# Each stage's moving rows at a start of its own modulo 256 bytes

### What is the reference?

```python
for l in range(DEPTH):                                   # DEPTH = 2
    g = norm_g[l]
    h = h + 0.5 * rmsnorm(swiglu(rmsnorm(h, g[0]), ffn_w_in[l, 0], ffn_w_out[l, 0]), g[1])
    hn = rmsnorm(h, g[2])
    u_pool, q, k, v, gate_pool, gate_attn = jnp.split(hn @ w_in[l], SPLITS, axis=-1)
    y_pool = pool_mixer(u_pool, pool_w_grp[l], pool_scale[l], w_pool_proj[l])
    y_attn = swa_attention(q, k, v, sinks[l]) @ w_attn_proj[l]
    merged = jax.nn.sigmoid(gate_pool) * y_pool + jax.nn.sigmoid(gate_attn) * y_attn
    h = h + rmsnorm(merged @ w_o[l], g[3])
    h = h + 0.5 * rmsnorm(swiglu(rmsnorm(h, g[4]), ffn_w_in[l, 1], ffn_w_out[l, 1]), g[5])
return h[:, N_META:]

def swiglu(x, w_in, w_out):
    gate, up = jnp.split(x @ w_in, 2, axis=-1)
    return (jax.nn.silu(gate) * up) @ w_out
```

### What was edited?

The two tiles x_hi, x_lo and the two tiles hid_hi, hid_lo keep their place, their row length and all their writers, readers and waits. Within the 48 spare elements of each row the data now begins at a shift that depends on the layer and the stage. A shift of 8 elements is 32 bytes, and the base is 64 modulo 256. A pair gives the shifts of the high and the low tile; in layer 1 some pairs differ by 4 elements, 16 bytes. Three places stay as they were: x for the mixer's input in layer 1, the stationary hid at the end, and the rows used by the early products. The same arithmetic is done.

```diff
--- before.py
+++ after.py
@@ -69,6 +69,8 @@
 EARLY_OLD, EARLY_OUT = 2, 5
 LINE, START = 256, 64
 ROW = -(-T * 4 // LINE) * LINE // 4
+X_SHIFT = (((8, 8), (24, 24), (32, 32), (40, 40)), ((8, 12), (0, 0), (16, 20), (40, 44)))
+HID_SHIFT = (((16, 16), (48, 48)), ((0, 4), (0, 0)))
 O_ROW, Z_ROW = T + 8, T + 4
 O_SHIFT = 4
@@ -187,8 +189,8 @@
         w_lo = sb("w_lo", [P, RING, KD * UW], F32R)
         h = sb("h", [P, KD, T])
         sb("to_start", [P, ((START - nc.sbuf_base) % LINE + LINE) // 4])
-        x_hi = sb("x_hi", [P, KD, ROW], F32R)[:, :, 0:T]
-        x_lo = sb("x_lo", [P, KD, ROW], F32R)[:, :, 0:T]
+        x_hi_rows = sb("x_hi", [P, KD, ROW], F32R)
+        x_lo_rows = sb("x_lo", [P, KD, ROW], F32R)
         y = sb("y", [P, KD, T])
         sq = sb("sq", [P, 2, T])
         acc = sb("acc", [P, T])
@@ -264,7 +266,7 @@
             return placed
 
         ffn_placed, mix_placed = place(ffn_items), place(mix_items)
-        hid_hi, hid_lo = (ffn_placed[name][0][:, :, 0:T] for name in ("hid_hi", "hid_lo"))
+        hid_hi_rows, hid_lo_rows = (ffn_placed[name][0] for name in ("hid_hi", "hid_lo"))
         gate_r, silu, up_r, hid_f = (ffn_placed[name][0] for name in ("gate_r", "silu", "up_r", "hid_f"))
         kT, v_tok, v_meta, v_pair, gates, pool_u = (mix_placed[name][0] for name in (
             "kT", "v_tok", "v_meta", "v_pair", "gates", "pool_u"))
@@ -407,9 +409,17 @@
 
         def early_operand(n, which, at):
 
-            hi, lo = (o_hi, o_lo) if n == 1 else (x_hi, x_lo)
+            hi, lo = (o_hi, o_lo) if n == 1 else (x_hi_rows[:, :, 0:T], x_lo_rows[:, :, 0:T])
             slot = (EARLY_OLD, EARLY_OUT)[which] + at
             return hi[:, slot, :], lo[:, slot, :]
+
+        def x_of(l, stage):
+
+            return [rows[:, :, at:at + T] for rows, at in zip((x_hi_rows, x_lo_rows), X_SHIFT[l][stage])]
+
+        def hid_of(l, f):
+
+            return [rows[:, :, at:at + T] for rows, at in zip((hid_hi_rows, hid_lo_rows), HID_SHIFT[l][f])]
 
         block = ctx.enter_context(nc.Block())
@@ -577,6 +587,7 @@
 
             def deep_three(u, l, q, x_at, starts, banks):
 
+                x_hi, x_lo = x_of(l, {0: 0, 2: 1, 4: 3}[q])
                 for n in range(3):
                     unit_split(u + n, l)
                 cut = first_columns(l * NORMS + q - 1)
@@ -619,6 +630,8 @@
                             last.then_inc(first_done if c % 2 == 0 else unit_done, 1)
 
             def first_three():
+
+                x_hi, x_lo = x_of(0, 0)
 
                 def product(c, k, low_weights, operand, start=False, stop=False):
                     return pe.matmul(bank[OPEN_BANKS[c]][:, 0:T], weights(c // 2, k, c % 2)[low_weights], operand[:, k, :],
@@ -734,6 +748,8 @@
                 pe.wait_ge(xhi_ready, l * 4 * KD + n + 1)
 
             def ffn(f, l, t0=0):
+                x_hi, x_lo = x_of(l, 3 * f)
+                hid_hi, hid_lo = hid_of(l, f)
                 u0, tile0 = U_FFN_IN[f], T_FFN_IN[f]
                 in_turn = (((4, 5), FFN_LAG), ((2, 3), 4), ((0, 1), FFN_LAG), ((2, 3), 4))
                 if l + f == 0:
@@ -789,6 +805,7 @@
 
             def end_out(l):
 
+                hid_hi, hid_lo = hid_of(l, 1)
                 u0 = U_FFN_OUT[1]
                 for n in range(2):
                     banks = END_BANKS[n]
@@ -910,7 +927,7 @@
 
             def after_kv(l, t0):
 
-
+                x_hi, x_lo = x_of(l, 1)
 
                 for n in range(1, 4):
@@ -964,6 +981,7 @@
                 for m in range(4):
                     b = 2 * (m % 2)
                     unit(U_AP + m, l, T_AP + 2 * m, (b, b + 1), 4, KD, o_hi, o_lo, t0=t0)
+                x_hi, x_lo = x_of(l, 2)
                 deep_pair(U_WO, l, x_hi, x_lo, lambda k: x_tile(2 * KD + k, l), t=T_WO, t0=t0)
                 unit(U_WO + 2, l, T_WO + 4, (0, 1), 4, KD, x_hi, x_lo, t0=t0)
                 unit_split(U_WO + 3, l)
@@ -1031,7 +1049,8 @@
                 act.wait_ge(post_var_done, n // 2 + 1)
                 act.activation(root[:, 0:3], post_var[:, 0:3], ACT.Sqrt).then_inc(root_done, 1)
 
-            def x_high(columns, h_before, k):
+            def x_high(n, columns, h_before, k):
+                x_hi, _ = x_of(n // NORMS, {0: 0, 2: 1, 4: 3}[n % NORMS])
                 act.wait_ge(h_ready, h_before + k + 1)
                 act.activation(x_hi[:, k, :], h[:, k, :], ACT.Copy, scale=columns[:, k:k + 1]).then_inc(xhi_ready, 1)
@@ -1054,7 +1073,7 @@
                 for k in range(1, KD):
                     if k == EARLY_OLD:
                         act.wait_ge(early_done, n // 2)
-                    x_high(columns, h_before, k)
+                    x_high(n, columns, h_before, k)
                     if k == EARLY_OUT:
                         act.activation(y[:, 0, :], bank[EARLY_BANKS[n // 2 % 3 - 1][1]][:, 0:T], ACT.Copy).then_inc(early_taken, 1)
                     if k in NEXT_SPLIT_AT:
@@ -1194,6 +1213,7 @@
                 act.activation(gates[:, m, :], gates[:, m, :], ACT.Tanh, scale=0.5).then_inc(tanh_done, 1)
 
             def merge_hi(m, l):
+                x_hi, _ = x_of(l, 2)
                 act.wait_ge(merged, l * KD + m + 1)
                 act.activation(x_hi[:, m, :], gates[:, m, :], ACT.Copy, scale=0.5).then_inc(xhi_ready, 1)
@@ -1202,6 +1222,7 @@
 
             def first_operand(k):
 
+                x_hi, _ = x_of(0, 0)
                 act.activation(x_hi[:, k, :], h[:, k, :], ACT.Copy, scale=g_all[:, k:k + 1]).then_inc(xhi_ready, 1)
 
             def first_square(k):
@@ -1411,6 +1432,7 @@
 
             def x_low(at, columns, k):
 
+                x_hi, x_lo = x_of(*divmod(at // KD, 4))
                 dve.wait_ge(xhi_ready, at + k + 1)
                 dve.scalar_tensor_tensor(out=x_lo[:, k, :], in0=h[:, k, :], scalar=columns[:, k:k + 1],
                                          in1=x_hi[:, k, :].bitcast(F32), op0=ALU.mult, op1=ALU.subtract
@@ -1441,6 +1463,7 @@
 
 
                 spread = small[:, S_BC:S_BC + T]
+                x_hi, _ = x_of(*divmod(at // KD, 4))
 
                 def normed(k, first=0, end=T):
                     dve.scalar_tensor_tensor(out=tmp[:, k % 2, first:end], in0=y[:, k, first:end],
```

### Where does the old version spend its time?

How to read it: one execution, slowest core, us unless ns; L and a number is a source line. 1 busy time by engine, 2 the same in 40 slices (tenths; PEclk the granted TensorE clock), 3 DMA queues, 4 the chain that set the end, 5 groups by cost and what they waited for, 6 DMA issues and landing times.

```text
span 1172.8 us, 23880 instructions
## 1 busy us (share of the span) xinstructions
PE 1163.3 (99%) x9269; PEld 1136.1 (97%) x9269; DVE 733.0 (62%) x1145; ACT 554.8 (47%) x818; POOL 430.8 (37%) x486
## 2 busy tenths in 40 slices
PE   9999999999999999999999999999999999999997
PEld 8999999999999999999999999999999999999986
DVE  7655546968666965544586555459676769755542
ACT  7433335637554653333454333356375556533441
POOL 1945500007211286551109555000082122955500
PEclk9999999999999999999999999999999999999999
DMA  9754458372365365535646543573723744654550
GB/s 295 257 179 156 147 179 233 123 232 72 91 190 170 108 216 179 170 121 196 205 134 216 179 157 133 189 226 109 247 82 93 213 145 144 216 179 161 189 170 36
DMA packets 197934, 197.58 MB, mean 168 GB/s; under 512 B 4448, under 2 KB 191200, under 8 KB 197856
## 3 DMA queue, kind: packets, MB, share of 16 engines
q1 hardware_dynamic: 197712, 196.44, 52.4%
q10 hardware_dynamic: 144, 0.05, 0.0%
HBM read 195.43 MB, written 1.05 MB: 168 GB/s over the span
## 4 chain that ended last, share of the span: by engine, by line
PE 92%; issue 3%; DVE 2%; ACT 1%; POOL 0%; DMA 0%; SPq 0%; DVEq 0%; ACTq 0%; POOLq 0%
PE bank L553 27%; PE bank L554 27%; PE bank L555 27%; PE bank L811 2%; PE bank L809 2%; PE bank L810 2%; DVE w_lo L1326 1%; PE bank L898 1%; PE bank L893 1%; PE bank L852 1%; PE bank L588 1%; PE bank L587 1%; PE bank L863 1%; PE bank L615 0%; PE bank L855 0%
## 5 line engine op out<-in xcount | busy, mean ns | idle before, releaser
L553 PE MATMUL bank<-x_hi,w_hi 128*128 128x272 f32 (+1 forms) x1991 | 573.8, 288 | 0.8 <-DVE w_lo L1732 0.8
L554 PE MATMUL bank<-x_lo,w_hi 128*128 128x272 f32 (+1 forms) x1991 | 568.4, 285 | 0.0
L555 PE MATMUL bank<-x_hi,w_lo 128*128 128x272 f32 (+1 forms) x1991 | 568.3, 285 | 0.0
L1009 ACT ACTIVATE w_hi<-raw 128x2048 fp32r<-128x2048 f32 (+3 forms) x201 | 339.0, 1693 | 401.7 <-PE bank L555 388.9
L1326 DVE TENSOR_TENSOR w_lo<-raw,w_hi 128x2048 fp32r<-128x2048 f32 (+3 forms) x203 | 420.3, 2076 | 143.2 <-ACT w_hi L1009 142.9
L553 PEld LDWEIGHTS bank<-x_hi,w_hi 128*128 128x128 f32 x1991 | 377.1, 189 | 1.9 <-issue 0.7
L554 PEld LDWEIGHTS bank<-x_lo,w_hi 128*128 128x128 f32 x1991 | 377.2, 189 | 0.3
L555 PEld LDWEIGHTS bank<-x_hi,w_lo 128*128 128x128 f32 x1991 | 377.1, 189 | 0.0
L1943 POOL TENSOR_TENSOR hid_hi<-silu,up_r 128x272 f32 x88 | 142.5, 1619 | 149.8 <-DVE up_r L1520 144.3
L555 PE MATMUL bank<-hid_hi,w_lo 128*128 128x272 f32 x528 | 151.3, 287 | 0.0
L553 PE MATMUL bank<-hid_hi,w_hi 128*128 128x272 f32 x528 | 151.3, 286 | 0.0
(11 more groups left out here) (219 smaller groups left out, 1323.5 us busy)
## 6 DMA issues: line engine op xcount, KB each, us to landing
raw<-in_ffn_w_in SPq DMA_DIRECT2D x84, 1024.0 KB, 5.0
raw<-in_w_in SPq DMA_DIRECT2D x24, 1024.0 KB, 5.6
raw<-in_ffn_w_out SPq DMA_DIRECT2D x24, 768.0 KB, 4.2
raw<-in_ffn_w_out SPq DMA_DIRECT2D x24, 640.0 KB, 3.9
raw<-in_ffn_w_out SPq DMA_DIRECT2D x10, 1024.0 KB, 5.0
raw<-in_w_in SPq DMA_DIRECT2D x16, 512.0 KB, 5.2
raw<-in_w_attn_proj SPq DMA_DIRECT2D x32, 256.0 KB, 4.3
raw<-in_w_o SPq DMA_DIRECT2D x8, 1024.0 KB, 5.6
```

The lines of the kernel that those rows point to most:

```text
L553: pe.matmul(ps[:, t0:T], w[0], a_hi[:, t0:T], start=start, stop=False)
L554: pe.matmul(ps[:, t0:T], w[0], a_lo[:, t0:T], start=False, stop=False)
L555: return pe.matmul(ps[:, t0:T], w[1], a_hi[:, t0:T], start=False, stop=stop)
L1009: last = act.activation(hi, w, ACT.Copy)
```

### How long did it take before?

| | before |
|---|---|
| time, median of 3 runs | 1174.55 us (1174.38 to 1174.77) |
| the profiled execution's own time | 1174.66 us |
| its span in the profile | 1172.8 us |
| TensorE busy | 1163.3 us, 99% of the span, 9269 matmuls |
| VectorE, ScalarE, GpSimd busy | 733.0, 554.8, 430.8 us |
| TensorE on the chain that ended last | 92% |

### Faster or slower?

New time over old: 1.0098, so slower.

| | before | after |
|---|---|---|
| median of 4 runs | 1174.66 us (1174.38 to 1175.84) | 1186.64 us (1186.18 to 1187.13) |
| ratio, 95% interval | | 1.0098 (1.0086 to 1.0110) |
| the profiled execution | 1174.66 us, span 1172.8 | 1186.55 us, span 1184.8 |
| TensorE busy | 1163.3 us | 1174.6 us |

A forecast was written before the change was run, and what follows sets the result against it. The prediction took TensorE, through the pitch of its matmuls, as the bound; 6960 moved matmuls at 1.8 ns make 12.5 us, of which about half, +6 us, was counted, giving 1181 us, range 1173 to 1190.

The forecast's parts named there:

- The bound: Whole kernel: TensorE, busy in 99% of the span, bounds it nearly everywhere, so only the pitch of the matmuls counts.
- The full price: All moved matmuls of x and hid, about 6960, each paying 1.8 ns: 12.5 us.
- the mean price of a moved row: From the o stage's 125.1 ns against 123.3 ns in x at 64: 1.8 ns for mixed places.
- halving that sum: Over all moved x and hid matmuls: about half of 12.5 us is counted, +6 us.
- places that are whole multiples of 64 bytes: Moved x and hid rows starting there: these above all may cost nothing; no separate size given.
- the last feed-forward input: Layer 1's last x, 256 columns at 128, at 120.1 ns: may gain; up to 3.4 ns on 1056 matmuls.
- that case for a faster kernel: 64 no optimum, o slow for uneven row distance alone, last feed-forward input sheds 3.4 ns: 1171 us; faster by over 0.2%: 0.18.
- the price of a place: In x and hid: a moving row's own start sets its matmul's cost, mixed places 1.8 ns above 64.

### Why was the prediction right in its direction and short in its size?

**The main cause.** TensorE is busy with overlapping matmuls in 99% of the span, and the distance between their starts depends on where their moving rows begin relative to the weight tiles, modulo 256 bytes. Before, the weights begin at 128 and the rows at 64, 192 bytes on, and 272 columns take 123.3 ns. The change brought them to 125.4 to 126.7 ns in eight stages, which is 14.5 us more, and the two stages with 256 columns from 120.0 to 118.3 and 117.8 ns, which is 2.4 us less; the kernel went from 1174.66 to 1186.64 us. That it is the distance was shown in two runs: with the weights alone moved by 128 bytes the old kernel took 1192.56 us with all x and hid rows where they were, and with weights and rows moved together it took 1174.66 us, beside 1174.97 us of the old kernel in the same session. The first of the two runs also moved the ring of raw weights and h; while no other engine worked on either, the pitch was 126.6 ns all the same, against 123.4 before. In the o stage, whose eight rows lie at eight places and were not moved, the pattern of dear and cheap rows shifted by just the four rows that make 128 bytes. By 272-column stages, with the rows' own place in brackets and the high and low rows at the same place:

| rows minus weights (mod 256) | pitch in ns, weights at 128 | pitch in ns, weights at 0 |
|---|---|---|
| 192 | 123.3 (rows at 64) | 123.4 (192) |
| 0 | 125.3 (128) | 125.3 (0) |
| 64 | 126.7 (192) | 126.7 (64) |
| 128 | 126.7 (0) | 126.7 (128) |
| 224 | 125.4 and 126.6 (96) | 125.3 (224) |
| 96 | 126.5 and 125.3 (224) | 125.4 (96) |
| 32 | 125.6 (160) | not tried |
| 160 | not tried | 123.6 (160) |

**The bound was read rightly.** The prediction said that only the pitch counts, since TensorE is busy in 99% of the span and nothing is added. The stages left alone kept their length to 0.02 us, and TensorE's busy time grew by 11.3 us of the 12. The other 0.7 us is idle time of TensorE, in the opening.

**The full price came near the outcome, in part by luck.** The prediction took the o stage, whose rows walk through all multiples of 32 bytes, for the mean price of a moved row: 1.8 ns on each of 6960 matmuls, 12.5 us. The kernel lost 12.0 us. But only 5712 of these matmuls became slower, by 2.4 ns in the mean and 2.0 to 3.3 by stage, and the other 1248 gave 2.4 us back. A price somewhat low and a count somewhat high nearly cancel.

**The step that failed was halving that sum.** The prediction counted half the price, 6 us, for two reasons: places that are whole multiples of 64 bytes might cost nothing, and the last feed-forward input might gain. The second came true and was worth 2.1 us. The first did not: with the weights at 128, rows at 128 took 125.3 ns, at 192 and 0 they took 126.7, the dearest of all. The halving had no row behind it, and the profile before spoke against it. In its o stage the four rows at 0, 64, 128 and 192 took 125.2 ns in the mean and the other four 125.3, if each distance is counted to the matmul that begins it; counted to the one that ends it, the first four took 124.5. Their neighbours lie elsewhere and their low halves 16 bytes off, so these are no prices of a whole stage, but none of it is the 123.3 ns of a place that costs nothing. The halving made the forecast 1181 us for a measured 1186.64.

**The gain at the end was foreseen as possible and came.** The prediction noted that 256 columns at 128 run 13.4 ns above their columns at 2.4 GHz, where 272 columns at 64 are 10.0 above, and that this stage might gain. It gained 2.2 ns a matmul, 2.1 us in its length. Two things do this, each by itself: with 256 columns, another place for both halves together took 117.3 and 117.8 ns, and 16 bytes between the halves at the old place took 117.8 and 117.9. With the new places in the two 256-column stages alone the kernel took 1173.22 us, 0.9988 of the old (0.9978 to 0.9998). The rest of that case for a faster kernel was wrong. It had 64 as no optimum for 272 columns either, but no place that was tried, with the weights at 128, is below 123.3 ns. It had the o stage slow for its uneven row distance alone, but evenly spaced rows took 125.3 to 126.7 ns at other places.

**The reason given was wrong.** The prediction spoke of the price of a place. The runs showed a price of a relation between two operands. The Trainium skill, "SBUF — State Buffer", section "Who interferes with whom", lists two read ports for TensorE, one for the moving operand and one for weight loads, as independent, and has the port pair of VectorE and GpSimd as the only source of contention. By that rule moving the weights alone would change nothing. The run that did so was 17.7 us slower, so here the measurement decides; why the relation between the two reads matters, no run shows.

**What stays open.** The distance fixes the pitch at 192, 0, 64 and 128 to 0.2 ns in every 272-column stage that had it. At 96 and 224 two values were seen, 125.3 to 125.4 and 126.5 to 126.6, in different stages or kernels at the same distance. The rule by which one or the other comes is not known.

### What carries over to other kernels?

Where matmuls run back to back, treat the start of the moving rows relative to the weight tiles, modulo 256 bytes, as a parameter of the kernel, and read its effect stage by stage from the distance between starts (window over count). A group's mean duration mixes stages that lose with stages that gain. The best distance belongs to the length of the row (192 bytes for 272 columns here, while 256 columns were slowest at 0, the distance that they had, and were not tried at 192), so stages of different shapes want different ones, and a buffer added ahead of the weights can cost as much as a wrong shift: 128 bytes of filler made this kernel 1.5% slower. A stage in the old profile whose rows happen to lie at many places gave the mean price of a move here to within a third (1.8 against 2.4 ns); that price should not be discounted without a row, and the stage's own rows, taken one by one, are the first place to look for one.

### What did the runs show of the hardware that was not expected?

- The pitch of 272 columns in f32r does not rise steadily with the distance. Most stages lie near 123.3, 125.3 to 125.6, or 126.7 ns, which at 2.4 GHz is 296, 301 and 304 cycles, 24 to 32 above the columns; single stages took 123.6 and 124.5. The Trainium skill, "TensorE: Matmul & The Clock Gate", section "Wait — 56ns, not 53.3ns?", has columns over clock and about 2.5 ns for back-to-back matmuls; an estimate by that page would be 113.3 + 2.5 = 115.8 ns. No stage with 272 columns came below 123.3 here.
- 16 bytes between the high and the low rows act by themselves: with 272 columns, rows at 64 and weights at 128 they cost 2.2 ns (125.55 against 123.3), with 256 columns, rows at 128, they gave 2.1 (117.9 against 120.0). With 272 columns and the weights at 0, hid at 64 took 124.5 ns with its low half at 80, and 126.7 with both halves at 64.
- A level can change inside a stage although rows and weights keep their places. In the changed kernel's second x stage of layer 0 (rows at 224, weights at 128), the second block of 48 matmuls ran at 125.4 ns, the third at 126.2, and all later ones at 126.7. With the places dealt out anew over the stages, the first x stage at 0, single runs of one program spread from 1179.16 to 1184.28 us, where the kernel before in the same session stayed within 1174.44 to 1176.95.
- The stationary inner tile at the end, with 512 columns of weights moving, felt the distance too: it took 1.5 us longer with the weights at 0 and the tile at its old place, and its old time with both moved.
